# A state space layer's direct input term: block-diagonal matmuls of 128 columns replaced by 32-column matmuls on a re-laid input

**Trace summary.** How to read it: one execution, slowest core, us unless ns; L and a number is a source line. 1 busy time by engine, 2 the same in 40 slices (tenths; PEclk the granted TensorE clock), 3 DMA queues, 4 the chain that set the end, 5 groups by cost and what they waited for, 6 DMA issues and landing times.

```text
span 1250.5 us, 22099 instructions; the slowest of 8 cores (1244.7 to 1250.5 us)
## 1 busy us (share of the span) xinstructions
PE 1210.7 (97%) x7738; PEld 663.3 (53%) x7738; DVE 669.3 (54%) x1382; ACT 397.4 (32%) x720; POOL 127.0 (10%) x210
## 2 busy tenths in 40 slices
PE   5999999999999999999999999999999899999997
PEld 1444444445565566655546544444455566656666
DVE  3457756473287449843371487579634633322226
ACT  3435311551223522233452224442243433001123
POOL 1112120120000000010120000000100000001100
PEclk9999999999999999999999999999999999999999
DMA  8769655496363244452394553346454155555523
GB/s 194 163 124 221 148 114 96 70 112 100 63 128 72 45 84 92 83 90 38 63 118 79 101 114 68 71 90 112 75 80 79 18 121 123 117 104 109 101 36 144
DMA packets 74827, 123.81 MB, mean 99 GB/s; under 512 B 27800, under 2 KB 42552, under 8 KB 74304
## 3 DMA queue, kind: packets, MB, share of 16 engines
q0 software_dynamic: 43632, 80.79, 42.2%
q1 hardware_dynamic: 31088, 41.61, 10.9%
HBM read 186.60 MB, written 18.58 MB: 164 GB/s over the span
## 4 chain that ended last, share of the span: by engine, by line
PE 87%; DVE 4%; DMA 3%; ACT 3%; issue 2%; DVEq 0%; SPq 0%; ACTq 0%; POOLq 0%
PE ps L1141 47%; PE ps L1153 23%; PE ps L1165 2%; PE psy L1354 2%; PE ps L1354 2%; PE psy L1165 2%; DVE hA_s L1587 1%; PE psy L1218 1%; PE ps L1190 1%; DMA xT_s<-xT 1%; DMA wf<-wgu 1%; PE psy L1123 1%; DMA wf<-wd 1%; DVE hB_s L1587 1%; PE ps L1199 1%
## 5 line engine op out<-in xcount | busy, mean ns | idle before, releaser
L1141 PE MATMUL ps<-hB_s,wf 128*128 128x384 bf16 (+1 forms) x2112 | 330.8, 317 | 4.8 <-DMA wf<-wgu 2.5
L1141 PE MATMUL ps<-hA_s,wf 128*128 128x512 bf16 x1376 | 304.8, 381 | 4.1 <-DVE hA_s L1587 2.9
L1153 PE MATMUL ps<-aT_s,wf 128*128 128x512 bf16 (+4 forms) x1628 | 303.6, 342 | 2.3 <-DMA wf<-wd 2.2
L1141 PEld LDWEIGHTS ps<-hB_s,wf 128*128 128x128 bf16 x2112 | 205.9, 98 | 125.4 <-issue 9.3
L1596 DVE TENSOR_TENSOR aT_s<-ps,sg_s 128x512 bf16<-128x512 f32 (+2 forms) x220 | 130.5, 595 | 263.0 <-PE ps L1141 223.9
L1409 ACT ACTIVATE sg_s<-ps 128x512 f32<-128x512 f32 (+2 forms) x220 | 114.1, 522 | 443.2 <-PE ps L1141 432.6
L1153 PEld LDWEIGHTS ps<-aT_s,wf 128*128 128x128 bf16 x1628 | 154.9, 98 | 136.2 <-issue 11.7
L1141 PEld LDWEIGHTS ps<-hA_s,wf 128*128 128x128 bf16 x1376 | 134.2, 98 | 164.7 <-issue 9.9
L1604 DVE SCALAR_TENSOR_TENSOR xT_s<-ps,xT_s 128x512 f32<-128x512 f32 (+4 forms) x168 | 95.9, 573 | 146.5 <-PE ps L1153 146.2
L2061 POOL DMA_DIRECT2D wf<-wgu x87 | 46.6, 536 | 646.2 <-PE ps L1141 492.3
L1393 ACT ACTIVATE hB_s<-xT_s 128x384 bf16<-128x384 f32 (+3 forms) x104 | 47.5, 476 | 75.5 <-DVE xT_s L1604 46.4
(11 more groups left out here) (246 smaller groups left out, 998.2 us busy)
## 6 DMA issues: line engine op xcount, KB each, us to landing
wf<-wgu POOLq DMA_DIRECT2D x87, 512.0 KB, 6.3
wf<-wd POOLq DMA_DIRECT2D x59, 352.0 KB, 4.7
scr_tab<-hB_s SPq DMA_DIRECT2D x8, 512.0 KB, 4.9
hA_s<-scr_tab SPq DMA_DIRECT2D x16, 256.0 KB, 3.4
hB_s<-scr_tab SPq DMA_DIRECT2D x16, 256.0 KB, 3.6
yT<-xT_s SPq DMA_DIRECT2D x8, 512.0 KB, 3.1
xT_s<-xT SPq DMA_DIRECT2D x4, 768.0 KB, 6.7
yT<-xT_s SPq DMA_DIRECT2D x8, 384.0 KB, 2.4
```

Of the source, the lines that this page charges most:

```text
L1141: mm = e.matmul(ps[b][:, :n], w4[:, u, kc, :], m.hs(kc, ti), start=kc == 0, stop=kc == KC - 1)
L1153: mm = e.matmul(ps[b][:, :n], w3[:, jj, :], m.as_(jj, ti)[:, o:o + n], start=jj == 0, stop=jj == NJH - 1)
```

**Old kernel.**

| what | value |
|---|---|
| time, median of 3 runs | 1253.09 us (1251.17 to 1427.4) |
| time of the profiled execution | 1252.05 us |
| span of the profiled core (slowest of 8) | 1250.5 us (the cores: 1244.7 to 1250.5) |
| granted TensorE clock, mean of that core | 0.997 |
| TensorE matmul busy | 1210.7 us, 97% of the span |
| VectorE busy | 669.3 us, 54% |
| ScalarE busy | 397.4 us, 32% |
| GpSimd busy | 127.0 us, 10% |
| chain that ended last | TensorE 87%, VectorE 4%, DMA 3%, ScalarE 3% |

**Reference program.**

```python
def s5_block(u, x0, ...):                       # u (b, l, 512): 32 groups of 16 channels, 64 complex states each
    lam_bar = jnp.exp(lam * dt)
    b_bar = ((lam_bar - 1.0) / lam)[..., None] * b_mat
    bu = jnp.einsum('blgc,gpc->blgp', ug, b_bar)
    bu = bu.at[:, 0].add(lam_bar * x0)
    _, xs = lax.associative_scan(combine, (a, bu), axis=1)
    y = jnp.real(jnp.einsum('gcp,blgp->blgc', c_mat, xs)).reshape(bsz, l, D_SSM)
    y = y + d_skip * uf
    y = jax.nn.gelu(y)
    ...
```

**Change tried.**

`Kin` changes its layout. Before, it held for each offset `l - s` a 128x128 matrix that is zero outside the 32x32 blocks on its diagonal, so each output token `l` took `l + 1` matmuls on u. Now it holds, for each group of 32 channels and each `l`, a matrix whose 128 rows are the 32 channels of the four tokens `s` (zero for `s > l`) and whose 32 columns are the output channels; it is multiplied with the re-laid u, and the four groups of 32 channels write different partitions of PSUM. To get its rows on the right partitions the setup writes the small matrices to DRAM (`kino`) and reads them back in 16 transfers (`kin`). The buffer of the re-laid u, which was refilled by halves as `z` went on, is gone; all four tiles are read back into the place where u itself was, at the start of the stage. The sample tokens use their re-laid copy `uxs` in the same way.

```diff
-        self.ux = sb("ux_s", [128, 4, HN], BF16)
-        self.Kin = sb("Kin_s", [128, 4, 4, 128], BF16)
+        self.Kin = sb("Kin_s", [128, 4, 4, 4, 32], BF16)
+        self.ux = [m[:, 1088 * (i + 1):1088 * (i + 1) + 1024].rearrange("p (a n) -> p a n", a=4) for i in range(4)]
...
     def ssm(self, half):
-        for j in range(2):
-            self.add('u_in', half, 0, j, self.ux_had[j])
+        self.add('u_in', half, 0)
         self.add('tab', half, 0, tab[0] + self.tabs_out)
         self.add('tab', half, 1, tab[1] + self.tabs_out)
+        for kt in range(1, 4):
+            self.add('u_in', half, kt)
...
-            if pr % 2:
-                self.ux_had[pr // 2 % 2] = [(S.z, (half, pr))]
-                if pr + 3 < 16:
-                    self.add('u_in', half, pr // 4 + 1, pr // 2 % 2, self.ux_had[pr // 2 % 2])
...
             elif kind == 'z':
-                en.wait_ge(S.dma('ux%d' % (pl // 2)), (half, kt, 3))
+                en.wait_ge(S.dma('ux%d' % kt), (half, 3))
...
             elif kind == 'y':
-                en.wait_ge(S.setd, 'kin')
-                for ti in HALF[half]:
-                    en.wait_ge(S.uev, (half, 'u', kt, ti))
+                en.wait_ge(S.dma('kin'), (3, 3))
+                en.wait_ge(S.dma('ux%d' % kt), (half, 3))
...
                 for l in range(4):
-                    for s in range(l + 1):
-                        mm = e.matmul(m.psY[:, l, :], m.Kin[:, kt, l - s, :], m.uS[kt][:, s, 0:HN], start=False, stop=s == l, skip_group_check=True)
+                    for pl in range(4):
+                        mm = e.matmul(m.psY[32 * pl:32 * pl + 32, l, :], m.Kin[:, kt, pl, l, :], m.ux[kt][:, pl, :],
+                                      start=False, stop=True, skip_group_check=True)
...
             elif kind == 's_y':
                 for l in range(4):
-                    for s in range(l + 1):
-                        mm = e.matmul(ys[:, kt, l, :], m.Kin[:, kt, l - s, :], m.uS[kt][:, s, HN:HN + 16],
-                                      start=False, stop=s == l, skip_group_check=True)
+                    for pl in range(4):
+                        mm = e.matmul(ys[32 * pl:32 * pl + 32, kt, l, :], m.Kin[:, kt, pl, l, :], m.uxs[:, kt, pl, :],
+                                      start=False, stop=True, skip_group_check=True)
...
         for kt in range(4):
-            stt(m.KPd[:, kt, :], m.eye, m.dsk[:, kt:kt + 1], kp[:, 4 * kt, :], mul, add)
-            yield None, c
-        for pl in range(4):
-            rs = slice(32 * pl, 32 * pl + 32)
-            cp(m.Kin[rs, :, 0, rs], m.KPd[rs])
-            yield None, c
-            cp(m.Kin[rs, :, 1:4, rs], kp[rs].rearrange("p (k t) n -> p k t n", t=4)[:, :, 1:4, :], 'kin' if pl == 3 else None)
-            yield None, c
+            stt(m.kc[:, kt, 0, :], m.eye, m.dsk[:, kt:kt + 1], kp[:, 4 * kt, :], mul, add)
+            yield None, c
+        cp(m.kc[:, :, 1:4, :], kp.rearrange("p (k t) n -> p k t n", t=4)[:, :, 1:4, :], 'kin')
+        yield 'kin_out', c
...
+                elif a[0] == 'kin_out':
+                    en.wait_ge(S.setd, 'kin')
+                    e.dma_start(out=m.kd.rearrange("a c k t n -> (a c) k t n"), in_=m.kc).then_inc(*S.dma('kino')(0))
+                    en.wait_ge(S.dma('kino'), 0)
+                    en.wait_ge(S.clear, 'kin')
+                    for s in range(4):
+                        for pl in range(4):
+                            e.dma_start(out=m.Kin[32 * s:32 * s + 32, :, pl, s:4, :], in_=m.kd[pl, :, :, 0:4 - s, :]).then_inc(*S.dma('kin')((s, pl)))
...
             elif kind == 'u_in':
-                half, kt, j, had = a
+                half, kt = a
                 en.wait_ge(S.dma('uo%d' % kt), half)
-                en.after(had)
                 for s in range(4):
-                    e.dma_start(out=m.ux[32 * s:32 * s + 32, 2 * j:2 * j + 2], in_=m.ud[half, kt, 2 * j:2 * j + 2, :, s, 0:HN].rearrange("l c n -> c l n")
-                                ).then_inc(*S.dma('ux%d' % j)((half, kt, s)))
+                    e.dma_start(out=m.ux[kt][32 * s:32 * s + 32], in_=m.ud[half, kt, :, :, s, 0:HN].rearrange("l c n -> c l n")
+                                ).then_inc(*S.dma('ux%d' % kt)((half, s)))
```

More of the change, by code:

```diff
@@ L212, in io @@
         self.ud = self.nc.dram_tensor("scr_u", [2, 4, 4, 32, 4, 272], BF16).ap()
+        self.kd = self.nc.dram_tensor("scr_k", [4, 32, 4, 4, 32], BF16).ap()
         self.tabd = self.nc.dram_tensor("scr_tab", [8, 128, 2, 2, HN], F32).ap()
@@ L317, in alloc @@
         self.C0m = R[:, 4224:4736].bitcast(BF16).rearrange("p (a r g c) -> p a r g c", a=16, r=2, g=2)
-        self.KPd = R[:, 4736:4864].rearrange("p (k n) -> p k n", k=4)
+        self.kc = R[:, 5984:6240].bitcast(BF16).rearrange("p (k t n) -> p k t n", k=4, t=4)
         self.eye = R[:, 4864:4896]
@@ L420, in __init__ @@
         self.tabs_on = False
-        self.ux_had = [[], []]
         self.samp_live = False
@@ L1225, in tensor @@
                 en.wait_ge(S.dma('bzi'), (3, 3))
-                en.wait_ge(S.dma('ux%d' % (pl // 2)), (half, kt, 3))
+                en.wait_ge(S.dma('ux%d' % kt), (half, 3))
                 en.after(had)
                 for r in range(2):
-                    mm = e.matmul(ps[4 + pr % 2][:, HN * r:HN * r + HN], m.BzU[:, kt, pl, r, :], m.ux[:, pl, 0:HN],
+                    mm = e.matmul(ps[4 + pr % 2][:, HN * r:HN * r + HN], m.BzU[:, kt, pl, r, :], m.ux[kt][:, pl, :],
                                   start=r == 0, stop=True, skip_group_check=True)
@@ L1267, in tensor @@
                 ys = ps[7][:, 0:256].rearrange("p (k l b) -> p k l b", k=4, l=4)
-                en.wait_ge(S.setd, 'kin')
-                en.wait_ge(S.uev, (1, 'u', kt, 4))
+                en.wait_ge(S.dma('kin'), (3, 3))
+                en.wait_ge(S.dma('uxs'), (3, 3))
                 en.wait_ge(S.sxb, 0)
@@ L2036, in setup_dve @@
         en.wait_ge(S.kin, 3)
-        en.wait_ge(S.clear, 'kin')
         for kt in range(4):
-            stt(m.KPd[:, kt, :], m.eye, m.dsk[:, kt:kt + 1], kp[:, 4 * kt, :], mul, add)
+            stt(m.kc[:, kt, 0, :], m.eye, m.dsk[:, kt:kt + 1], kp[:, 4 * kt, :], mul, add)
             yield None, c
-        for pl in range(4):
-            rs = slice(32 * pl, 32 * pl + 32)
-            cp(m.Kin[rs, :, 0, rs], m.KPd[rs])
-            yield None, c
-            cp(m.Kin[rs, :, 1:4, rs], kp[rs].rearrange("p (k t) n -> p k t n", t=4)[:, :, 1:4, :], 'kin' if pl == 3 else None)
-            yield None, c
+        cp(m.kc[:, :, 1:4, :], kp.rearrange("p (k t) n -> p k t n", t=4)[:, :, 1:4, :], 'kin')
+        yield 'kin_out', c
     def gpsimd(self, en):
```

**Effect.** Run time stayed within half a per cent, down by 0.46%.

The changed kernel takes 1245.73 us (median of 20 runs) beside 1252.51 us for the kernel before (20 runs). The ratio is 0.9954 with a 95% interval of 0.9943 to 0.9965, that is 5.8 us less (0.0046 x 1252.5), between 4.4 and 7.1. Runs in which a die ran at a lower granted clock are left out of every ratio and mean span here. (The two medians, taken over all runs, differ by 6.8 us, inside that interval.)

A forecast was written before the change was run, and what follows sets the result against it. The prediction took TensorE, busy 97% of the span, as the bound; 4.9 us from the prompt tiles and at most 0.85 from the sample tokens gave 5.7 at most, taken as 4.5: 1248.6 us, between 1244.5 and 1253.5.

The forecast's parts named there:

- TensorE bounds these stretches: State space stage threaded through feed-forward matmuls, 396-530 and 740-900 us: TensorE time removed shortens the run by nearly as much.
- Sixteen narrow matmuls should cost 0.50 us: Input part of each prompt output tile: sixteen 32-column matmuls replace ten taking 1.11 us; 0.6 us less per tile, 4.9 over eight.
- The sample tokens give up to 0.85 us: Sample tokens' input part: 64 narrow matmuls costing 0.75 us replace 40 costing 1.6; another 0.85 us at most.
- Some of the sum will be returned in small waits: Whole run: of at most 5.7 us saved, small waits take some back, so 4.5 us was taken.
- Staging and setup are off the path: Setup's VectorE copies and SyncE transfers, some 130 us before first need, and earlier, larger loads of re-laid u: no effect.
- The strongest way to the other side: Re-laid u queued ahead of later rotation tables: vector chain starts microseconds late in both halves, holds projections; 1257 us, no separate chance.

**Why the prediction was right, and which of its terms were off.**

The forecast was 1248.6 us against 1253.09 (4.5 us less), between 1244.5 and 1253.5, with no change beyond 2% as by far the likeliest. Measured were 1245.73 us and 5.8 us less (interval 4.4 to 7.1): the direction, the range and the size held.

The main cause is TensorE time. The direct input part of the state space output takes 0.44 us per output tile as sixteen 32-column matmuls spread over four column groups (matmuls of one column group write the same 32 partitions of PSUM), where the ten 128-column matmuls took 1.11 us. With the ten put back and everything else of the change kept, the kernel took 1251.9 us, a ratio of 0.9998 to the kernel before. A second, small cause is worth about 1 us of the mean span of the cores: the new staging (the re-laid u read back whole and early) and setup (16 transfers that spread the small matrices, in place of seven VectorE copies).

**TensorE bounds these stretches, so its time shortens the run by nearly as much.** Right. With nine of the ten old matmuls of each tile left out, 7.8 us of TensorE time, the kernel took 7.3 us less (interval 4.8 to 9.9), and the mean span of the cores fell by 6.9. In the stretch from 740 to 900 us TensorE is busy 157.93 us after the change and was busy 157.92 before: later work moved up into the time saved.

**Sixteen narrow matmuls should cost 0.50 us, so 0.6 us goes per tile, 4.9 over eight.** Right in mechanism, a little small: a tile got 0.67 us shorter (2.10 to 1.43), 5.4 us over eight. I had priced them by the state matmuls before them, 0.99 us for 32, and those held 0.10 us of the change back to full-width matmuls. Followed by narrow ones the same 32 take 0.89 us, and the sixteen 0.44.

**The sample tokens give up to 0.85 us.** Too large. I took 64 matmuls at half the busy time of the 128 state matmuls, but their own group measures 1.2 us where the 40 took 1.6, so 0.4 us goes by busy time and 0.3 from start to start. The small form for 16 tokens gains little, since its 64 matmuls replace only 40.

**Some of the sum will be returned in small waits, so 4.5 of the 5.7 us remain.** Right in kind, too large in size. With the new matmuls on the old staging the mean span of the cores fell by 5.1 us for 5.6 us of TensorE time, with nine of the ten left out by 6.9 for 7.8, and over all the kernels that were run a microsecond of TensorE time moved the span by 0.9: some 0.6 us is returned, not 1.2. Which waits return it was not followed up. The interval of the ratio, 4.4 to 7.1 us, cannot tell 4.5 from 5.8 by itself; the 6.1 us of the mean span, known to 0.6, can.

**Staging and setup are off the path.** This put at nothing a term that is worth about a microsecond. The new staging and setup with the old matmuls have a mean span of 1245.6 us, against 1246.5 for the kernel before; on the slowest core the difference is within the noise. The traces show where most of it arises: from the first of the setup's 32-column matmuls, at about 215 us, to the first matmul on the re-laid u, TensorE took 115.8 us before and 115.1 after, 115.2 with the old matmuls on the new staging and 115.8 with the new matmuls on the old (median of the eight cores each). So about 0.7 us is gained ahead of the scan, and the fewer transfers during the scan cannot be the source of that. TensorE's waits for VectorE at the projections of this stretch fell from 2.3 to 1.8 us (before, then after; us in all, times, longest):

```profile
PE ps L1165 <- DVE hA_s L1587: 2.3, 7, 0.8
PE ps L1162 <- DVE hA_s L1584: 1.8, 5, 0.8
```

That the seven VectorE copies fewer do this is likely but was not tried alone.

**The total.** That the 5.7 us of TensorE time by the rows (5.4 + 0.3) come so close to the 5.8 measured is partly luck: the 0.6 us that is returned and the microsecond that staging and setup give nearly cancel.

**The strongest way to the other side, a vector chain that starts late because all the re-laid u is queued at once (1257 us).** It did not happen. The transfers do land later (median 4.1 us after 3.4, worst 10.7 after 6.8), but the first matmul on the re-laid u has the same 1.8 us of idle time, released by VectorE. From there to the first output tile of a half TensorE takes 38.3 us before and after in the first half, and 43.1 before and 42.5 after in the second (mean of the eight cores). ScalarE, which takes each finished output tile, waited 19.0 us in all for the eight tiles after the change and 25.0 us before, about the 5.4 us by which the tiles became shorter. Here are the two answers on that step, after and before:

```profile
L1451 ACT ACTIVATE rt_s<-psy x8: 1023/1023/1025, 371.7 to 888.2; 128x1024 f32<-128x1024 f32 x8
...
  PE psy L1245: 19.0, 8
```
```profile
L1454 ACT ACTIVATE rt_s<-psy x8: 1024/1024/1025, 373.6 to 894.6; 128x1024 f32<-128x1024 f32 x8
...
  PE psy L1249: 25.0, 8
```

The first tile is taken up 1.9 us sooner (373.6 to 371.7) and the last 6.4 us sooner (894.6 to 888.2): between the two slowest cores the gain grows tile by tile, by 4.5 us over the seven tiles from the first to the last.

What makes the narrow form cheap is settled too. With all sixteen matmuls of a tile on one column group, the kernel took 1255.0 us, a ratio of 1.0028, and a tile's sixteen took 1.84 us up to the next step; on two groups 0.97, on four 0.54. On one group they start 109 ns apart, whether or not the next one adds to the same place in PSUM. Narrowness by itself buys nothing here; groups that work at the same time do. The Trainium skill says so in "TensorE: Matmul & The Clock Gate", section "Part 3: Packing small matmuls — row/col tiling": small matmuls placed on different tiles of the array run concurrently. This case's trace agrees, with those three times.

**What to carry to other kernels.**

A block-diagonal matrix on TensorE wastes the columns outside its blocks: if the moving operand can be had with the contraction filling all 128 partitions, 32-column matmuls on four column groups cost a quarter each (0.44 us for sixteen here, against 1.11 for ten full ones), and the count of matmuls that matters is a quarter of the count in the program. Before making such a change, check that the operand is already re-laid for another step and that TensorE is the engine that sets the pace in that stretch; then the gain can be read off a tile's timeline, from the start of the tile's first matmul to the start of the next step (0.67 us, eight times). Price a short group by start-to-start times with the same kind of neighbour behind it, since the change of matmul width has a cost of its own (about 0.10 us here). And a sum that meets the measured time does not prove its terms: here a return that was put too high and a gain that was put at nothing nearly cancelled, and only runs of each part alone showed it.

**What the runs showed of the hardware that I had not expected.**

- Order within a tile's sixteen matmuls hardly matters. With the matmuls of one column group listed together in the program, the kernel took 1246.53 us (ratio 0.9952 to the kernel before, as with the groups in turn), and the recorded starts still came in fours, 110 ns apart. With all sixteen on one group they came one by one, 109 ns apart, so each of these fours must have been spread over groups. The Trainium skill, "TensorE: Matmul & The Clock Gate", section "Part 3: Packing small matmuls — row/col tiling", states that matmuls start and end strictly in program order, with no reordering; with that, each group's four would have followed each other at the 0.109 us that one group needs, and the sixteen would have taken at least 1.4 us (thirteen such steps, as only the last of one group can share a step with the first of the next). The trace shows 0.57 us. So the order was not that of the program text; the records name no column group, and do not show whether it changed ahead of the engine, which would leave the rule standing, or within it.
- Going from 32-column back to 128-column matmuls costs about 0.10 us: 32 state matmuls take 0.99 us up to a full-width follower and 0.89 up to a narrow one. The Trainium skill, "TensorEngine Tiling (Array Packing)", section "Key Properties", says that a change of tiling mode drains the engine; these times agree with that, though they do not show that a drain is what takes the 0.10 us: one full-width weight load lasts as long (98 ns in the median).
- A 128x32 matmul of 256 columns moved costs 0.109 us when its neighbours are on the same column group, as much as a 128x128 one (0.111 us).
